# Inner layer norms: the rounded half of H from ScalarE in one step, the full value from GpSimd

### What does this kernel compute?

```python
def post_norm(x, y, g, b):
    return layer_norm(ALPHA * x + y, g, b)
def modulate(x, shift, scale):
    return x * (1 + scale) + shift
...
        xp = post_norm(xp, mod_p[2] * yp, ln_g[i, 0], ln_b[i, 0])
        xs = post_norm(xs, mod_s[2] * ys, ln_g[i, 0], ln_b[i, 0])
        hp = modulate(xp, mod_p[3], mod_p[4])
        hs = modulate(xs, mod_s[3], mod_s[4])
        fp = conv_ffn(hp, ffn_w_up[i], ffn_conv_w[i], ffn_conv_b[i], ffn_w_down[i])
```

### What was edited?

ScalarE writes `Hh` straight from X by the linear step, so the rounding is in its write. GpSimd computes the same linear step into `h32` itself, drains, and subtracts `Hh` from it. The wait for a free `h32` buffer moves from ScalarE to GpSimd. In the second half (320 columns of context and latent tokens, which have different factors) the linear step is two instructions, of 128 and 192 columns.

```diff
--- before.py
+++ after.py
@@ -650,8 +650,16 @@
 
                 for i, h in enumerate(HALVES):
                     c = cols_of(h)
+                    at = KT * (2 * n + i)
                     for j in range(KT):
-                        pool.wait_ge(hh_hi, KT * (2 * n + i) + j + 1)
+                        pool.wait_ge(xn_ready, at + j + 1)
+                        if j >= 2:
+                            pool.wait_ge(hh_lo, at + j - 1)
+                        for t0, t1, m in PART[h]:
+                            nc.gpsimd.tensor_scalar(h32[j % 2][:, t0:t1], X[:, j, t0:t1], la[:, j, m:m + 1], lb[:, j, m:m + 1],
+                                                    ALU.mult, ALU.add)
+                        pool.drain()
+                        pool.wait_ge(hh_hi, at + j + 1)
                         nc.gpsimd.tensor_tensor(Hl[:, j, c], h32[j % 2][:, c], Hh[:, j, c].bitcast(F32), ALU.subtract).then_inc(hh_lo, 1)
                         if i == j == 0:
                             add_half(n, 1)
@@ -1432,12 +1440,9 @@
                 at = KT * (2 * n + i)
                 c = cols_of(HALVES[i])
                 act.wait_ge(xn_ready, at + j + 1)
-                if j >= 2:
-                    act.wait_ge(hh_lo, at + j - 1)
                 for t0, t1, m in PART[HALVES[i]]:
-                    fn(h32[j % 2][:, t0:t1], X[:, j, t0:t1], ACT.Identity, scale=la[:, j, m:m + 1], bias=lb[:, j, m:m + 1])
-                act.drain()
-                nc.scalar.copy(Hh[:, j, c], h32[j % 2][:, c]).then_inc(hh_hi, 1)
+                    last = fn(Hh[:, j, t0:t1], X[:, j, t0:t1], ACT.Identity, scale=la[:, j, m:m + 1], bias=lb[:, j, m:m + 1])
+                last.then_inc(hh_hi, 1)
 
             def y_tile(n, i, j):
```

### What did one profiled run look like?

One profiled execution on the slowest core, in us unless ns is written; L12 is line 12 of the kernel. 1 busy time (PEld: TensorE's weight loads), 2 busy tenths in 40 slices (PEclk: granted clock), 3 DMA queues, 4 the chain that ended last, 5 costly groups with the idle time before them and its releaser, 6 DMA issues.

```text
span 1744.3 us, 30097 instructions
## 1 busy us (share of the span) xinstructions
PE 1690.6 (97%) x11440; PEld 1590.4 (91%) x11440; DVE 1090.5 (63%) x1758; ACT 703.5 (40%) x1142; POOL 640.9 (37%) x317
## 2 busy tenths in 40 slices
PE   6999999899999999999999999999999999999996
PEld 4888888598989999899998899998999999999996
DVE  2776777756866515767458664645878861487824
ACT  4455555526332212223237554655463331233324
POOL 4222112356433333323455222124745333333444
PEclk9999999999999999999999999999999999999998
DMA  9312222521444213453221212211212222122221
GB/s 362 132 60 72 67 63 76 212 78 44 183 181 168 89 68 121 168 195 130 84 70 44 75 50 76 76 49 53 87 38 72 74 92 68 69 73 74 84 84 61
DMA packets 59769, 170.97 MB, mean 98 GB/s; under 512 B 7944, under 2 KB 20488, under 8 KB 59664
## 3 DMA queue, kind: packets, MB, share of 16 engines
q1 hardware_dynamic: 51584, 163.33, 27.1%
q10 hardware_dynamic: 8080, 6.18, 1.1%
HBM read 161.07 MB, written 4.74 MB: 95 GB/s over the span
## 4 chain that ended last, share of the span: by engine, by line
PE 73%; DVE 8%; ACT 5%; POOL 4%; issue 4%; DVEq 3%; ACTq 1%; DMA 1%; SPq 0%; POOLq 0%
PE pj L757 59%; POOL wlo L621 3%; PE mO L1242 2%; ACT pr L1596 2%; PE psO L1009 2%; PE pfrow L782 1%; PE psS L974 1%; DVEq L2339 1%; PE st_va L757 1%; POOL ss L635 1%; DVE pr L2353 1%; PE mO L757 1%; PE st_mu L757 1%; PE mS L1198 1%; DVE sm L2338 1%
## 5 line engine op out<-in xcount | busy, mean ns | idle before, releaser
L591 POOL TENSOR_TENSOR wlo<-wraw,whi 128x1024 fp32r<-128x1024 f32 (+1 forms) x118 | 307.8, 2609 | 740.5 <-ACT whi L1384 739.7
L757 PE MATMUL pj<-Hh,whi 128*128 128x320 f32 x2192 | 521.5, 317 | 5.2 <-ACT Hh L1577 4.0
L757 PE MATMUL pj<-Hh,wlo 128*128 128x320 f32 x2192 | 505.3, 309 | 0.0
L757 PE MATMUL pj<-Hl,whi 128*128 128x320 f32 x2192 | 502.3, 309 | 0.0
L757 PEld LDWEIGHTS pj<-Hh,whi 128*128 128x128 f32 x2192 | 365.0, 189 | 29.3 <-issue 20.8
L757 PEld LDWEIGHTS pj<-Hh,wlo 128*128 128x128 f32 x2192 | 368.6, 188 | 0.3
L757 PEld LDWEIGHTS pj<-Hl,whi 128*128 128x128 f32 x2192 | 367.6, 188 | 0.3
L1384 ACT CAST whi<-wraw 128x1024 fp32r<-128x1024 f32 (+1 forms) x168 | 187.5, 1116 | 263.1 <-PE pj L757 227.6
L2246 DVE SCALAR_TENSOR_TENSOR fcv<-fus,vec,fcv 128x127 f32<-128x127 f32 (+1 forms) x176 | 204.3, 1202 | 14.4 <-issue 13.8
L1390 ACT COPY fus<-pj 128x640 f32<-128x640 f32 x84 | 58.3, 696 | 384.3 <-PE pj L757 384.3
L2108 DVE SCALAR_TENSOR_TENSOR X<-pj,mods,X 128x128 f32<-128x128 f32 (+5 forms) x114 | 43.1, 434 | 207.4 <-PE pj L757 207.3
(11 more groups left out here) (371 smaller groups left out, 2408.4 us busy)
## 6 DMA issues: line engine op xcount, KB each, us to landing
wraw<-in_w_up SPq DMA_DIRECT2D x84, 512.0 KB, 3.5
fwr<-in_w_ada SPq DMA_DIRECT2D x56, 512.0 KB, 5.7
wraw<-in_w_dn SPq DMA_DIRECT2D x32, 704.0 KB, 4.0
wraw<-in_w_qkv SPq DMA_DIRECT2D x24, 512.0 KB, 3.5
wraw<-in_w_mlin SPq DMA_DIRECT2D x24, 512.0 KB, 3.4
awr<-in_w_ada SPq DMA_DIRECT2D x16, 512.0 KB, 10.4
awr<-in_w_ada SPq DMA_DIRECT2D x16, 256.0 KB, 7.9
wraw<-in_w_wo SPq DMA_DIRECT2D x8, 512.0 KB, 3.5
```

The source lines that it names most:

```text
L591: nc.gpsimd.tensor_tensor(wlo[k][:, 0:width], wraw[k][:, 0:width], whi[k][:, 0:width].bitcast(F32), ALU.subtract).then_inc(w_lo, 1)
L757: last = mm(out[:, c, 0:HALF], w, x[:, j, c * HALF:(c + 1) * HALF], start=(j == 0 and n == 0), stop=(j == n_k - 1 and n == 2))
```

### How long did it take before?

| | |
|---|---|
| median of 3 runs | 1747.86 us (1747.69 to 1748.56) |
| the profiled execution's own time | 1746.07 us |
| its span in the profile | 1744.3 us |
| TensorE matmul busy | 1690.6 us, 97% |
| VectorE busy | 1090.5 us, 63% |
| ScalarE busy | 703.5 us, 40% |
| GpSimd busy | 640.9 us, 37% |
| share of TensorE in the chain that ended last | 73% |

### What was expected?

The prediction put GpSimd's low halves (Hl), which TensorE needs before leaving a half, on the path. Losses of 1.35 + 1.35 + 0.5 = 3.2 us, plus about 0.7 for VectorE contention, gave 1751.8 us, range 1748.6 to 1755.5.

### What happened to the run time?

The kernel now needs 1.2% more time.

The changed kernel took 1770.58 us (median of 4 runs, 1766.49 to 1770.84), the kernel before 1747.82: the ratio is 1.0124, 95% interval 1.0112 to 1.0136. The profiled execution of the changed kernel has a span of 1769.0 us, 24.7 more than before.

What follows compares the result with a forecast made beforehand.

Steps and rivals of the forecast that it cites:

- the one that sets the pace: In three layer norms: GpSimd, formerly idle between subtractions, also makes the full value, at 1.42 to 1.5 us per tile.
- GpSimd's two-scalar operation: GpSimd's added linear step in each tile: 0.88 us at best for 640 columns, by columns about 0.46 for 320.
- the first half would end 1.35 us later: First half of a norm: seven tiles at 1.42 us end near 421.9 instead of 420.5, on the path.
- GpSimd would keep ahead: Second half of norms 0 and 2: TensorE has 7 us of other products, then 7.04 of the pair, so no loss.
- 1.35, 0.5 and 1.35: Forecast us added to norms 0, 1 and 2: later first-half end in 0 and 2, later last Hl in 1.
- strongest way to the other side: TensorE's gaps before Hh close, GpSimd's operation costs under 0.3 us, each norm gains 0.5 us: 1746.4 us.
- Contention with VectorE: GpSimd's added work contending with VectorE: about 0.7 us in all, added to the norms' sum.

### Why the prediction missed

**What was right.** The prediction said that GpSimd would turn from an engine that waits for ScalarE into the one that sets the pace, since TensorE needs every Hl before it leaves a half, and that the kernel would be slower. Both hold. The main cause of the 22.8 us is GpSimd's added linear step and its drain: with that part alone, and ScalarE left as it was, the kernel took 1770.63 us, and with ScalarE's one-step rounding alone (and the full value left out) it took 1742.25, beside 1747.63 for the kernel before.

**The term that was mis-sized.** The prediction forecast 1751.8 us (1748.6 to 1755.5). It took GpSimd's two-scalar operation at 0.88 us for 640 columns and went by columns to 0.46 us for 320, hence 1.42 to 1.5 us per tile in both halves. Measured were 0.61 us for 320 columns, and 0.93 for the pair of 128 and 192. From 320 and 640 columns follow 0.84 ns per column and 0.34 us per instruction ((0.88 - 0.61) / 320, and 0.61 - 320 x 0.00084); two instructions over the same 320 columns would then cost 0.95, close to the 0.93 seen. The pace was 1.61 us in the first half and 1.94 in the second. That the second half has two instructions where the first has one was in the diff and found no place in the sum. With one instruction there as well the kernel took 1762.87 us, so the second instruction per tile is 7.7 of the 22.8 us.

The Trainium skill (GPSIMD Engine Reference, section 3.1) puts the body of a GpSimd loop of at most two operations at 1.03 cycles per element, and names a dispatch cost for each instruction besides. With the 1.2 GHz of the same section that is an estimate of 0.86 ns per column. The traces agree with the rate, 0.84 ns, and show the fixed part as 0.34 us.

**What followed from it.** The prediction said that the first half would end 1.35 us later; in norm 0 it was 3.3 (from ScalarE's first step to the last Hl of the half 14.3 us, against 11.0). It said that in the second half of norms 0 and 2 GpSimd would keep ahead, since TensorE has 7 us of other products first and then 7 us of the pair. That step failed: eight tiles at 1.94 us are 15.5 us, and with the VectorE collision below GpSimd took 16.9 us (426.21 to 443.13), more than the 14.1 that TensorE has to do. The path ran over GpSimd alone for 24 us. With one instruction per tile in the second half the step does hold, just: TensorE then ended last in norms 0 and 2, and they were 2.8 us shorter. The norms became 6.1, 7.3 and 6.5 us longer, where 1.35, 0.5 and 1.35 were forecast.

**What hid behind it.** The prediction's strongest way to the other side was that TensorE's gaps before Hh close and each norm gains 0.5 us. The gain exists, and is larger: 1.8, 3.0 and 1.8 us per norm in the run that leaves GpSimd's step out (1742.25 us). That run leaves out the full value altogether, so it shows what the earlier Hh is worth and is no kernel to use. While the low halves come last little of it shows: the norms of the changed kernel are 0.3 to 0.8 us shorter than with GpSimd's part alone, and the times are the same.

**Contention with VectorE** was put at 0.7 us in all, the second term that was too small. In the second half of norm 0 alone a subtraction and the linear step behind it took 1.36 and 1.90 us instead of 0.87 and 0.93, 1.46 us more; at the same place it was 1.5 in norm 1 (2.45 instead of 0.93) and 1.4 in norm 2, 4.4 us together, on GpSimd's path. They lie where VectorE splits a weight tile. In the kernel before two subtractions took 0.5 us longer at that place, but GpSimd did not end last there. Timeline of VectorE in the changed kernel:

```profile
429.14 0.69 DVE L2242 TENSOR_SCALAR whi<-wraw 128x1024 fp32r<-128x1024 f32 x1 [0.16 <-issue]
429.93 1.72 DVE L2244 TENSOR_TENSOR wlo<-wraw,whi 128x1024 fp32r<-128x1024 f32 x1
```

VectorE's subtraction ends at 431.65. The GpSimd pair that starts at 430.56 ends 1.90 us later, 0.97 more than alone, and 1.09 us of it overlap VectorE's. The Trainium skill (SBUF — State Buffer, section "SBUF: two separate sides") says that VectorE with two SBUF inputs and a GpSimd instruction that reads SBUF share one port pair, held by whoever starts first for the whole instruction. For this pair the trace agrees in place and roughly in size. No run took the VectorE work away, so this share is argued and not shown.

**TensorE's clock** was not in the prediction. After norm 1, near whose end TensorE was busy 4.92 of 8 us, the granted clock was 0.51, and the gate products were read 2.2 us later. About 1.0 of this came back at once, as a wait of TensorE for VectorE of that size fell away, so it cost about 1.1 us. With the change in norm 1 alone (1756.75 us) the clock fell there again, and the stretch up to norm 2 was as long as before. In norm 2 TensorE waited for the low halves too (8.0 us in its weight loads, where it was 10.5 in norm 1), and the clock stayed at 1.00. That gaps in TensorE's work bring the lower level with them is seen in these traces; that they do so each time is not, and their price is small beside the norms.

**What stays open.** The norms make 19.9 of the 24.7 us between the two profiled executions. Of the rest, 1.3 us come with a low clock at 1212 us (0.71), and 2.4 us are there when norm 0 begins, though no instruction differs in either place. Such stretches come and go between kernels that are alike there. In the window from 38 to 46 us the clock was 1.00 in the kernel before and with ScalarE's part alone, 0.79 in the changed kernel, with the single linear step and with the change in norm 1 alone, and 0.59 with GpSimd's part alone; norm 0 began 2.4, 1.1, 0.9 and 3.2 us late in the last four and 0.3 early with ScalarE's part alone. Runs of the unchanged kernel differ by up to 6.8 us (1745.73 to 1752.54). So these microseconds may be no effect of the change; how many of them are the clock's, and why it fell there, was not settled.

### What carries over to other kernels?

Before work is handed to an engine with idle time, count what one round of the loop costs it afterwards, instructions times their fixed cost and columns times their rate, and compare it with the round of the engine that waits for it. Idle time between short instructions says how long the present round is, and is no reserve for one more instruction each. Here the one-step rounding gained 5.4 us as long as nobody computed the full value, and the full value on GpSimd cost more than that. The two belong together, since the low half needs the full value: what the change is worth is decided by which engine makes it. No run tried another one.

### What did the runs show of the hardware that was not expected?

GpSimd's linear step with two per-partition factors: by form (busy us and mean ns behind the bar, collisions with VectorE included), in the changed kernel:

```profile
L659 POOL TENSOR_SCALAR h32t<-X,la,lb 128x320 f32<-128x320 f32 x24 | 15.3, 638 | 10.9 <-DVE X L2180 10.9
L659 POOL TENSOR_SCALAR h32t<-X,la,lb 128x128 f32<-128x128 f32 x24 | 13.1, 548 | 0.0
L659 POOL TENSOR_SCALAR h32t<-X,la,lb 128x192 f32<-128x192 f32 x24 | 13.1, 547 | 0.0
```

128 and 192 columns cost nearly the same, 0.45 and 0.50 us where nothing collides (the pair that starts at 433.45), and 320 only 0.61. By 0.34 us and 0.84 ns per column, the fixed part is the larger one below some 400 columns, an estimate. A drain between two dependent GpSimd instructions stands for another 0.15 us (the step that starts at 424.60 ends at 425.21, the subtraction starts at 425.35); without one, the next instruction starts as the last ends.

At the lower clock the gate products started every 0.27 us, at the higher one every 0.15 (in the changed kernel, before and after 955.0).
